# Inverse blocks of a gated delta rule kernel: 32-row blocks in memory, 8 transfers where there were 14, and another place for three items

## What was changed

Both tensors in device memory hold three blocks of 32 rows and 32 columns per matrix (the last has 24 rows of use). Three writes take the pairs out, two reads fetch the 16-row diagonal blocks (half 0 and half 1 of every 32-row block), two writes take the inverses back, one read fetches them as whole 32-row blocks. Both tensors are filled with zeros at the start. Of group 0 the pairs are written ahead of the wait for `v1b` and the gate rows, and read after them. The sync queue takes the inverses out and loads the weights of m1 before it waits for `attn_d` and loads the gate row of the next group; in group 0 the inverses go out after the load. Item m0 moves one place earlier, m1 one place later, on TensorE and ScalarE. At the start ScalarE does `pair_decay(0)` after `square(0)`, VectorE `convolve(1, 0)` before the exponents.

```diff
...
@@ -360,9 +360,9 @@
             v0 = lambda h, a, b: [("v0" + h, i + 1, a, b)] if nxt else [("z0" + h, i, a, b)]
             own = lambda name: [(name, i, 0, 1)]
             out = lambda name: [(name, i - 1, 0, 1)] if i > 0 else []
-            return {(1, 0): q("qa", 0, 4) + own("v0na"), (1, 1): q("qa", 4, 8) + out("ms") + own("m0") + own("v0nb"),
+            return {(1, 0): q("qa", 0, 4) + own("v0na") + own("m0"), (1, 1): q("qa", 4, 8) + out("ms") + own("v0nb"),
                     (2, 0): q("qb", 0, 4) + own("v1na"), (2, 1): q("qb", 4, 8) + own("v1nb"),
-                    (3, 0): q("ka", 0, 4) + own("m1"), (3, 1): q("ka", 4, 8) + (own("mt") if i == FOLDS[0] else []),
+                    (3, 0): q("ka", 0, 4), (3, 1): q("ka", 4, 8) + own("m1") + (own("mt") if i == FOLDS[0] else []),
                     (4, 0): q("kb", 0, 4) + own("kna"), (4, 1): q("kb", 4, 8) + own("knb"),
                     (5, 0): v0("a", 0, 4), (5, 1): v0("a", 4, 8), (6, 0): own("m2") + v0("b", 0, 4),
                     (6, 1): v0("b", 4, 8)}[l, part]
@@ -448,8 +448,8 @@
         nrow = nc.dram_tensor("norm_rows", (QK_HEADS, 4, HALF), F32, kind="Internal").ap()
         mrow = nc.dram_tensor("mean_rows", (QK_HEADS, 4, HALF), F32, kind="Internal").ap()
         grow = nc.dram_tensor("gate_rows", (V_HEADS, L), F32, kind="Internal").ap()
-        pair16 = nc.dram_tensor("pair_blocks", (MATS, NB16 * B16, B16), F32, kind="Internal").ap()
-        inv16 = nc.dram_tensor("inverse_blocks", (MATS, NB16 * B16, B16), F32, kind="Internal").ap()
+        pair32 = nc.dram_tensor("pair_blocks", (MATS, 3 * B32, B32), F32, kind="Internal").ap()
+        inv32 = nc.dram_tensor("inverse_blocks", (MATS, 3 * B32, B32), F32, kind="Internal").ap()
         w_gdn = t["gdn_w_in"][0].rearrange("(k p) n -> p k n", p=P)
         w_mod = t["w_mod_2"][0].rearrange("(k p) n -> p k n", p=P)
 
@@ -2651,30 +2651,31 @@
             def used(name, n):
                 sp.wait_ge(*up("side_mm", side_no(name, n)))
 
-            def blocks(q):
-                w = min(B16, C - B16 * q)
-                return slice(B16 * q, B16 * q + w), w
-
-            def pairs_out(n):
+            def diagonal(blocks, h):
+                return blocks.rearrange("m (r j) i -> (m r) j i", r=3)[:, B16 * h:B16 * h + B16, B16 * h:B16 * h + B16]
+
+            def block_half(h):
+                return W16[3 * MATS * h:3 * MATS * (h + 1)].rearrange("p (j i) -> p j i", i=B16)
+
+            def pairs_write(n):
                 sp.wait_ge(*up("nprep", n + 1))
-                for q in range(NB16):
-                    x, w = blocks(q)
-                    sp.dma_start(pair16[:, x, 0:w].rearrange("m j i -> j m i"),
+                for x in ROWS:
+                    sp.dma_start(pair32[:, x, 0:x.stop - x.start].rearrange("m j i -> j m i"),
                                  NT[x].rearrange("p (m n) -> p m n", m=MATS)[:, :, x]).then_inc(s["nd_out"], 16)
-                sp.wait_ge(*up("nd_out", 16 + 16 * NB16 * (n + 1)))
-                sp.dma_start(W16, pair16.rearrange("m (q j) i -> (m q) (j i)", q=NB16)).then_inc(s["nd_in"], 16)
+
+            def pairs_read(n):
+                sp.wait_ge(*up("nd_out", 16 + 48 * (n + 1)))
+                for h in range(2):
+                    sp.dma_start(block_half(h), diagonal(pair32, h)).then_inc(s["nd_in"], 16)
 
             def inverses_out(n):
                 sp.wait_ge(*up("sv_d", n + 1))
-                sp.dma_start(inv16.rearrange("m (q j) i -> (m q) (j i)", q=NB16), W16).then_inc(s["nu_out"], 16)
+                for h in range(2):
+                    sp.dma_start(diagonal(inv32, h), block_half(h)).then_inc(s["nu_out"], 16)
 
             def inverses_in(n):
-                sp.wait_ge(*up("nu_out", 16 * (n + 1)))
-                for q in range(NB16):
-                    x, w = blocks(q)
-                    at = B16 * (q % 2)
-                    sp.dma_start(Kc[x].rearrange("p (m n) -> p m n", m=MATS)[:, :, at:at + w],
-                                 inv16[:, x, 0:w].rearrange("m j i -> j m i")).then_inc(s["nu_in"], 16)
+                sp.wait_ge(*up("nu_out", 16 + 32 * (n + 1)))
+                sp.dma_start(Kc.rearrange("p (m n) -> p m n", m=MATS), inv32.rearrange("m r i -> r m i")).then_inc(s["nu_in"], 16)
 
             sp.dma_start(vecs[:, 0:VECS_W], t["vecs"]).then_inc(s["vec_in"], 16)
             sp.dma_start(wba_in, t["gate_weights"]).then_inc(s["vec_in"], 16)
@@ -2686,25 +2687,30 @@
             mod_weights(0, 0)
             used("kb", 0)
             qk_weights(1)
+            sp.wait_ge(*up("csil_z", 2))
+            for blocks, done in ((pair32, "nd_out"), (inv32, "nu_out")):
+                sp.dma_start(blocks.rearrange("m r i -> (m r i)").rearrange("(p n) -> p n", p=3 * B32), Kc).then_inc(s[done], 16)
+            sp.wait_ge(*up("nd_out", 16))
+            sp.wait_ge(*up("nu_out", 16))
+            pairs_write(0)
             used("v1b", 0)
             v_weights(1)
-            sp.wait_ge(*up("csil_z", 2))
-            sp.dma_start(pair16.rearrange("m r i -> (m r i)").rearrange("(p n) -> p n", p=NB16 * B16), Kc[:, 0:MATS * B16])\
-                .then_inc(s["nd_out"], 16)
             sp.wait_ge(*up("act_g", 8))
             for c in range(NCH):
                 sp.dma_start(grow[:, c * C:(c + 1) * C], gcT[c * V_HEADS:(c + 1) * V_HEADS, :]).then_inc(s["grow_out"], 16)
             sp.wait_ge(*up("grow_out", 16 * NCH))
-            sp.wait_ge(*up("nd_out", 16))
-            pairs_out(0)
+            pairs_read(0)
             for i in range(QK_HEADS):
+                if i > 0:
+                    inverses_out(i)
+                used("m0", i)
+                mod_weights(i, 1)
                 if i + 1 < QK_HEADS:
                     sp.wait_ge(*up("attn_d", i + 1))
                     sp.dma_start(gcrow.rearrange("p (h n) -> p h n", h=2),
                                  grow[2 * i + 2:2 * i + 4, :].partition_broadcast(P)).then_inc(s["grow_in"], 16)
-                inverses_out(i)
-                used("m0", i)
-                mod_weights(i, 1)
+                if i == 0:
+                    inverses_out(i)
                 inverses_in(i)
                 if i > 0:
                     sp.wait_ge(*up("r2_d", i))
@@ -2728,7 +2734,8 @@
                     used("v1b", i + 1)
                     gemm_out_load(sp, 1)
                 if i + 1 < QK_HEADS:
-                    pairs_out(i + 1)
+                    pairs_write(i + 1)
+                    pairs_read(i + 1)
                     used("z1b", i)
                     z_weights(i + 1)
             used("m2", QK_HEADS - 1)
@@ -3252,11 +3259,11 @@
                 nxt = n < QK_HEADS
                 nc.scalar.preload_act_table_set(LN_EXP)
                 natural("v0na", i)
+                mod_row("m0", i)
                 if nxt:
                     raw("qa", n)
                 if i > 0:
                     mean_rows(i - 1)
-                mod_row("m0", i)
                 natural("v0nb", i)
                 natural("v1na", i)
                 if nxt:
@@ -3264,10 +3271,10 @@
                 else:
                     early_part("w0a", i)
                 natural("v1nb", i)
-                mod_row("m1", i)
                 if nxt:
                     decays(n)
                     raw("ka", n)
+                mod_row("m1", i)
                 if i == FOLDS[0]:
                     mod_cols(i)
                 natural("kna", i)
@@ -3326,13 +3333,13 @@
             raw("kb", 0)
             for name in ("g0a", "g0b", "g1a", "g1b"):
                 decay(name, 0)
-            pair_decay(0)
             act.wait_ge(*up("csil_z", 1))
             for n, name in enumerate(("c", "cctx")):
                 A(csil[:, n::32], cols(name), ACT.Silu).then_inc(s["c_act"], 1)
             silu(0, 0)
             silu(1, 0)
             square(0)
+            pair_decay(0)
             raw("v0a", 0)
             nc.scalar.preload_act_table_set(LN_EXP)
             norm_log(0, 0)
@@ -3490,7 +3497,7 @@
 
             def block_inverses(n):
 
-                dve.wait_ge(*up("nd_in", 16 * (n + 1)))
+                dve.wait_ge(*up("nd_in", 32 * (n + 1)))
                 w = W16.rearrange("p (j i) -> p j i", i=B16)
                 for k in range(B16 - 2, 0, -1):
                     x, y, size = slice(0, k), slice(k + 1, B16), B16 - 1 - k
@@ -3504,7 +3511,7 @@
 
             def start_inverse(n):
 
-                dve.wait_ge(*up("nu_in", 16 * NB16 * (n + 1)))
+                dve.wait_ge(*up("nu_in", 16 * (n + 1)))
                 dve_link(V.tensor_tensor(c12(TUc[:, 1]), ident32, c12(Kc[0:C]), ALU.subtract))
                 V.transpose(Tw, Uw).then_inc(s["invT"], 1)
 
@@ -3657,10 +3664,10 @@
             dve.wait_ge(*up("const2_in", 16))
             chunk_gates(0)
             convolve(0, 0)
+            convolve(1, 0)
             for name in ("g0a", "g0b", "g1a", "g1b"):
                 exponent(name, 0)
             bounded(0)
-            convolve(1, 0)
```

(2 more changed lines are left out.)

## The program it belongs to

```python
def gated_delta_rule_chunked(q, k, v, beta, g):
    ...
    decay = jnp.exp(jnp.where(incl, gc[..., :, None] - gc[..., None, :], -jnp.inf))
    kb = k * beta[..., None]
    vb = v * beta[..., None]
    m = jnp.einsum('bhnid,bhnjd->bhnij', kb, k) * jnp.where(strict, decay, 0.0)
    ...
    sol = lax.linalg.triangular_solve(m + eye, rhs, left_side=True, lower=True, unit_diagonal=True)
    u, w = sol[..., :dv], sol[..., dv:]
    ...
    def step(state, xs):
        ...
        v_new = u_c - jnp.einsum('bhcd,bhde->bhce', w_c, state)
        o_c = jnp.einsum('bhcd,bhde->bhce', qd_c, state) + jnp.einsum('bhij,bhje->bhie', a_c, v_new)
        state = state * gl_c[..., None, None] + jnp.einsum('bhcd,bhce->bhde', kd_c, v_new)
        return state, o_c
    ...

def adaln_params(cond, w_mod, b_mod):
    return jnp.split(jax.nn.silu(cond) @ w_mod + b_mod, 6, axis=-1)
```

## Where the time went without the edit

| | |
|---|---|
| time, median of 3 (range) | 2035.16 us (2034.1 to 2043.54) |
| profiled execution, its own time | 2040.18 us |
| span of the profiled execution | 2038.4 us |
| TensorE busy | 1984.3 us, 97% |
| VectorE busy | 1055.9 us, 52% |
| ScalarE busy | 618.0 us, 30% |
| chain that ended last | PE 87%, DVE 6%, DMA 4% |
| of the chain, by line | DMA of the modulation weights 3% |

### One profiled run, no edit

One profiled execution on the slowest core, in us unless ns is written; L12 is line 12 of the kernel. 1 busy time (PEld: TensorE's weight loads), 2 busy tenths in 40 slices (PEclk: granted clock), 3 DMA queues, 4 the chain that ended last, 5 costly groups with the idle time before them and its releaser, 6 DMA issues.

```text
span 2038.4 us, 30646 instructions
## 1 busy us (share of the span) xinstructions
PE 1984.3 (97%) x12760; PEld 1519.2 (75%) x12760; DVE 1055.9 (52%) x2283; ACT 618.0 (30%) x1263; POOL 0.2 (0%) x4
## 2 busy tenths in 40 slices
PE   8799999999999999999999999999999999999999
PEld 6587787778778886767765575765775688888888
DVE  4565665666663135665563146643477464566522
ACT  4243333333422224444443134322355210000000
POOL 0000000000000000000000000000000000000000
PEclk9899999999999999999999999999999999999999
DMA  5324333333352521111212322110101133333140
GB/s 172 102 84 131 111 110 106 109 117 101 94 145 59 150 78 32 36 34 34 68 41 63 85 87 63 44 43 21 42 21 42 42 93 109 90 96 83 58 134 21
DMA packets 219332, 160.62 MB, mean 79 GB/s; under 512 B 34211, under 2 KB 213307, under 8 KB 218939
## 3 DMA queue, kind: packets, MB, share of 16 engines
q1 hardware_dynamic: 219195, 158.67, 26.7%
HBM read 155.28 MB, written 3.37 MB: 78 GB/s over the span
## 4 chain that ended last, share of the span: by engine, by line
PE 87%; DVE 6%; DMA 4%; ACT 1%; issue 1%; SPq 0%; DVEq 0%; ACTq 0%
PE PS L2808 14%; PE PS L2043 13%; PE PS L2053 7%; PE PS L932 5%; PE PS L1793 4%; PE PS L872 4%; PE PS L1795 3%; PE PS L495 3%; DMA ring<-in_w_mod 3%; PE PS L1798 3%; PE PS L1968 3%; PE PS L472 2%; PE PS L1001 2%; PE PS L914 2%; PE PS L915 2%; PE PS L3017 1%
## 5 line engine op out<-in xcount | busy, mean ns | idle before, releaser
L2808 PE MATMUL PS<-hn_all,ring 128*128 128x264 f32 x1536 | 394.1, 393 | 0.0
L2808 PEld LDWEIGHTS PS<-hn_all,ring 128*128 128x128 f32 x1536 | 280.0, 191 | 49.0 <-issue 7.4
L932 PE MATMUL PS<-big,ring 128*128 128x256 f32 (+1 forms) x384 | 111.8, 450 | 0.0
L932 PEld LDWEIGHTS PS<-big,ring 128*128 128x128 f32 x384 | 72.6, 190 | 36.0 <-issue 29.3
L3414 DVE SCALAR_TENSOR_TENSOR scr<-scr,vecs 128x528 f32<-128x528 f32 x96 | 73.5, 766 | 29.2 <-ACT scr L3141 26.9
L1793 PE MATMUL PS<-ring,hn_all 128*128 128x256 f32 x384 | 88.0, 382 | 0.0
L2043 PE MATMUL PS<-scr 128*128 128x256 f32 x352 | 83.8, 380 | 1.0 <-DVE scr L2530 0.9
L2043 PE MATMUL PS<-hn_all,scr 128*128 128x256 f32 x352 | 83.3, 379 | 0.4 <-DVE hn_all L2538 0.4
L1793 PEld LDWEIGHTS PS<-ring,hn_all 128*128 128x128 f32 x384 | 71.3, 190 | 10.7 <-issue 0.8
L2043 PEld LDWEIGHTS PS<-scr 128*128 128x128 f32 x352 | 66.6, 190 | 11.0 <-DVE scr L2530 2.1
L2043 PEld LDWEIGHTS PS<-hn_all,scr 128*128 128x128 f32 x352 | 66.8, 190 | 9.9 <-DVE hn_all L2538 0.8
(11 more groups left out here) (510 smaller groups left out, 3719.6 us busy)
## 6 DMA issues: line engine op xcount, KB each, us to landing
ring<-in_w_mod SPq DMA_DIRECT2D x24, 1024.0 KB, 7.3
ring<-in_gdn_w_in SPq DMA_DIRECT2D x16, 1024.0 KB, 5.8
ring<-in_w_in SPq DMA_DIRECT2D x12, 1024.0 KB, 5.4
hn_all<-in_w_ffn_in SPq DMA_DIRECT2D x22, 512.0 KB
ring<-in_w_ffn_in SPq DMA_DIRECT2D x22, 512.0 KB, 5.3
ring<-in_gdn_w_in SPq DMA_DIRECT2D x16, 512.0 KB, 5.3
ring<-in_gdn_w_out SPq DMA_DIRECT2D x8, 1024.0 KB, 6.7
ring<-in_mla_w_in SPq DMA_DIRECT2D x8, 1024.0 KB, 5.3
```

The lines of the kernel that those rows point to most:

```text
L932: ins = mm(PS[:, MOUT[j % 2], x], wslot(m % 4, P, 16)[:, k, :], oq[:, k, x], start=(k == 0), stop=(k == 15))
L2808: ins = mm(o, wslot(slot_, 256)[:, k, m * P:(m + 1) * P], hn[:, k, b * HALF:(b + 1) * HALF], start=(k == 0), stop=(k == KD - 1))
```

## On the chip

The edit saved 0.68% of the run time.

The changed kernel takes 2024.45 us (median; 2023.47 to 2028.22), the kernel before, run beside it, 2038.18 us (2034.1 to 2043.54): a ratio of 0.9932, 95% interval 0.9915 to 0.9949, so 14 us or 0.7% faster.

The account below looks back on a forecast made before the run. The prediction took TensorE, busy 97% of the span, to bound the kernel. It summed 4.5 us in group 0 and 6.5 us in groups 1 to 7 to 11 us (0.5%), forecasting 2024 us, range 2015 to 2033.

Parts of the forecast that it names:

- The first group's load goes out before the inverses, that wait nearly goes, and the inverses become the limit: Group 0: issuing the second modulation row's load before the inverses nearly ends its 12.8 us wait; the round trip then limits.
- 4.5 us gained in the first group: Group 0: the first 32-row product should start at about 85 us where it started at 89.52, gaining 4.5 us.
- The shorter round trip brings the product forward: Group 0: writing pairs ahead of gate rows, and one read-back issue where six took 2.62 us, shortens the round trip.
- the 1 us that the forecast allowed: Round trip: 1 us more each for the 16-wide diagonal reads and writes, which come in many short pieces.
- In groups 1 to 7 the product's operands then limit, 6.5 us gained: Groups 1 to 7: moved rows cover 8.2 us of weight waits, operands then limit; some 6.5 us of waits and clock go.
- about 1 us sooner: Groups 1 to 7: with one issue for six, the inverses were expected about 1 us earlier.
- Strongest way to the other side, the short pieces queue behind the 1 MB load, 2048 us: Every group: short pieces queue behind the load, each product starts 1.6 us later, about 2048 us; chance of slower 0.06.

## Review

### Why the prediction was right, and where it was not

**The main cause.** TensorE stood 21.0 us for the weights of the second modulation row, 12.85 us of it in the first head group. The new places of the first two modulation rows and the new order of the load queue take that down to 1.0 us, against 8.7 us of new waits for the inverses. Those two edits alone, in the kernel before with its 14 transfers, took 2026.78 us (ratio 0.9942, 0.9925 to 0.9959); all the rest of the change without them took 2039.95 us (1.0009, 0.9995 to 1.0024); the whole took 2024.45 us against 2038.18 us (0.9932, 0.9915 to 0.9949).

**The time, forecast at 2024 us: right, the closeness in part luck.** It was argued from the idle time of TensorE, which is busy 97% of the span, and not from the number of transfers. But the forecast was a gain of 11 us from a kernel at 2035.16 us, and measured was a gain of 14 us from 2038.18 us. Of the two terms of the sum, 4.5 us for the first group came out smaller and 6.5 us for the others larger, and 3.3 us of the latter came with a stall that the forecast did not know of.

**"The first group's load goes out before the inverses, that wait nearly goes, and the inverses become the limit": right.** The load is issued at 69.18 and not at 78.94 us, the wait falls from 12.85 to 0.96 us, and the first 32-row product now waits 8.20 us for the inverses; it starts at 83.97 us, forecast at about 85. With the old queue order put back, a wait of 10.2 us is back there and the kernel takes 2028.79 us. The Trainium skill, "DMA: Bandwidth & Descriptors", section "Rules for kernel authors", advises to issue a transfer early and to wait for it late; this trace agrees, with the 12.85 us that became 0.96.

**"4.5 us gained in the first group": 3.7 us.** The product starts 5.5 us sooner, but the clock was left out. TensorE stands 8.2 us before the product, its granted clock averages 0.66 from 75 to 90 us (0.54 before), and the product and the eight matmuls behind it take 1.49 and 3.38 us where they took 0.95 and 2.05 us. Of the 5.5 us, 3.7 us are left at the third modulation row. That is what TensorE stands less (12.85 us before, 0.96 and 8.20 us after): most of the wait was moved, and its cost in clock moved with it to other instructions.

**"The shorter round trip brings the product forward": right in direction, but the smaller part.** With the places and the queue order alone, fourteen transfers and no early writes, the product already starts at 84.97 us, where it was 89.52. In part that is the late row and its eight matmuls, which no longer stand between the load and the product; in part the inverses are there sooner. The forecast left out that the inverses' return is faster when the 1 MB load does not go out just ahead of it: from its first issue to VectorE's first use it took 5.27 us before (80.34 to 85.61) and 3.85 us with those two edits alone (79.89 to 83.74), with the same six issues. With the whole of the new order and the old fourteen transfers the product starts at 84.78 us, 0.8 us later than with eight, and the kernel takes 2024.87 us, no different within the intervals. The traces of these two in the first group give the sum of the 0.8 us. One issue for six on the way back saves 1.2 us (from the first issue to VectorE's first use 2.63 us, against 3.87 us). The diagonal transfers in short pieces take back more: the inverses' way out takes 2.67 us and not 1.65 us until the return is issued, the read of the pairs 2.64 us and not 1.97 us until VectorE uses them. The rest is the pairs' writes, three issues (1.33 us) for six (2.66 us) ahead of the gate rows. So the 1 us that the forecast allowed for each of the two diagonal transfers was 1.0 and 0.7 us. The Trainium skill, "DMA: Bandwidth & Descriptors", section "Rules for kernel authors", advises to coalesce many small transfers; here that gained nothing, since 8 for 14 with the old order took 2041.13 us (1.0014, 1.0002 to 1.0025): the number of transfers was not what TensorE waited for.

**"In groups 1 to 7 the product's operands then limit, 6.5 us gained": the step that failed.** They do not limit. In groups 1 to 6 the product has no wait, in group 7 one of 0.46 us; in group 1 VectorE takes the inverses 5.3 us sooner than before (156.10 for 161.35) and without waiting for the transfer. Of the 5.3 us, 3.7 us are the lead from the first group, which TensorE has too, so 1.6 us count. Even with six issues on the way back the inverses are there in time, in group 1 too. The forecast held their return to about 1 us sooner, because it took out issues alone; it left out that the queue no longer waits to load the next group's gate row before it takes the inverses out. Before, in group 1, they went out at 150.85 us, 1.6 us after VectorE was done with them at 149.26; now they go out at 145.62, right behind it (145.60). The margin is thin all the same: VectorE ends its part at 157.25 us, and the product starts at 157.31. So the 8.1 us of waits for weights in these groups went away whole, and with them about 1.6 us in group 1, where behind a wait of 2.47 us the row and the eight matmuls after it had run slow (1.91 and 2.85 us, now 1.07 and 2.05; the granted clock from 140 to 165 us averaged 0.93, now 1.00). Groups 1 to 7 gained 12.1 us in the profiled executions, of which 3.3 us belong to a stall that the forecast did not know of.

**"Strongest way to the other side, the short pieces queue behind the 1 MB load, 2048 us": it did not come.** The price is real, but the new order does not pay it. With the new round trip and the old order, where the load goes out just ahead of the return, the return takes 4.46 us in the first group (81.60 to 86.06) and not 2.63 us, the waits for weights rise from 21.0 to 22.9 us, and the kernel takes 2041.13 us. With the change the load is 8 us ahead of the inverses in the first group, and in the second one the inverses come back behind it but before VectorE is ready for them.

**What stays open.** Places and queue order overlap. With the old queue order alone put back only the first group's wait is left, and the kernel takes 2028.79 us. With the old places alone put back the profiled execution shows 3.5 us of waits for weights and spans 2024.6 us, yet the median is 2030.29 us (2026.41 to 2033.97); what the longer ones of its executions wait for was not seen.

### What to carry to other kernels

Read the one wait that the bounding engine has and ask which instruction in which queue issues its releaser, and what that queue was waiting for: here the 1 MB load stood behind a wait for VectorE's inverses that had nothing to do with it, and moving two rows and a few lines of the queue was worth 12 us, where six transfers fewer were worth none by themselves. Where a single-slot buffer is refilled between two uses, moving the uses apart and moving the issue up can each remove most of the waits, as here in groups 1 to 6, so undo both before crediting either. When a wait is removed, count the clock at the place where the engine will stand next.

### What the runs showed that was not expected

TensorE has a stall in group 4, in the second 32-row product, in all eight kernels, and the profile names nothing that releases it ("issue"). Its timeline before the change:

```profile
385.54 0.94 PE L2956 MATMUL PS<-scr 32*32 32x32 f32 x69
388.75 0.24 PE L2956 MATMUL PS<-scr 32*32 32x32 f32 x3 [2.27 <-issue]
```

The same place after it:

```profile
374.84 0.94 PE L2963 MATMUL PS<-scr 32*32 32x32 f32 x69
376.46 0.24 PE L2963 MATMUL PS<-scr 32*32 32x32 f32 x3 [0.68 <-issue]
```

In the four kernels with the old places of the rows the stall is 2.27, 2.63, 2.69 and 3.65 us, in the four with the new places 0.68 to 0.92 us. From the first product of that group to the third row TensorE took 17.70 us before (382.36 to 400.06) and 14.43 us after (371.65 to 386.08), so 3.3 us of the 15.1 us between the profiled executions are this: 1.6 us of the stall itself, the rest the eight matmuls behind it, which took 3.73 us before and 2.05 us after. The stall is short with the new places and long with the old ones, one execution of each kernel; that the places set it was not shown.

The packets of the DMA queues point to what TensorE may wait for there. Queue 8, of the kind "instruction", carries 101 packets of 16 KB in every kernel; of the stretch from 386.0 to 388.7 us before the change it shows:

```profile
q8 instruction: 1, 0.02, 2.5%
```

In all eight traces this one packet ends 1.3 to 1.6 us before TensorE goes on (before the change it runs from 386.31 to 387.39 us, and TensorE starts at 388.75; after it, from 374.17 to 375.14 for 376.46). The same holds for the two stalls of 0.5 us in group 3, before the change and with the old places put back alone. That fits a TensorE that has run out of instructions and waits for the next ones; no run tested it.

The remaining wait in group 0 does not come from the transfers of the round trip alone. In the chain of waits after the change, the read of the pairs stands behind the landing of the gate rows (start, length in us, what):

```profile
64.68 3.62 DMA gate_rows<-big
...
68.67 2.20 DMA scr<-pair_blocks
```

The pairs were written from 60.37 on, but the queue waits for the gate rows before it reads them back; whether the read can go first was not tried.
